# One tile first through every layer, three tiles beside its experts, and half of its value rows mixed by TensorE

## The chip, the core and the metric

The kernel runs on one core of a Trainium2 chip. The metric is the device time of one execution in microseconds (us). A core has TensorE for matrix products (PE in the profile; PEld is its weight load), VectorE (DVE), ScalarE (ACT), GpSimd (POOL), which here issues the gathers by row number, and SyncE (SP), which issues most other transfers. Each engine runs its own instructions in the order of the program, and they meet at semaphores.

## What is computed

One decoder layer over 512 tokens of 1024 numbers in float32, as four tiles of 128 tokens:

```
proj = rms_norm(h) @ w_in            # q, three kinds of k and v, gates, u, v, merge gates
y    = mg0 * (nsa_attention(...) @ w_nsa_out) + mg1 * (chunked_gmlp(u, v) @ w_gmlp_out)
h    = h + y @ w_mix_out
h    = h + memory_cross_attention(rms_norm(h), rms_norm(mem), w_xq, w_xkv, w_xo)
h    = h + peer_ffn(rms_norm(h), w_peer_q, sub_keys, peer_u, peer_v)
out  = rms_norm(h)
# peer_ffn, for each token and each of 8 heads: the 16 best of 16384 experts e, then
#   out += gate[e] * gelu(x . peer_u[e]) * peer_v[e]
```

The attention is causal, so tile t needs the keys and values of tiles 0 to t and nothing of later tiles. Each token needs 128 rows of `peer_u` and 128 of `peer_v`. A gather brings one row for each of the 128 tokens of a tile, 512 KB, and there are 1024 gathers, 256 for each tile.

## The kernel before

The work is cut into a chunk 0, tile 0, and a chunk 1, tiles 1 to 3 (`CHUNKS`). It runs in three parts.

The first part has the norms, the projections and the attention of all four tiles. The projections stream 512 columns, all tokens at once (`product`, L705, and `rows`, L716, where tokens are the weights and 256 columns of a panel stream). The list `FIRST` sets its order, and every engine walks the same list. An attention step (`attend`, L834 on PE) takes one unit (tile, branch, head): scores of unit i, the product with the values of unit i-4, and the turn of the probabilities of unit i-2. The later layers of tile 0, in `items(0)`, are spread between the attention steps: `y` (projections a and b and two merge gates, L877), `mix`, `nx` (norm), `xq`, `xa` (memory attention), `xo`, `np` (norm).

The second part is the experts of tile 0, in 64 groups G of two experts (`GE0`). On DVE a group is one `weigh0` (L1560), two dots (L1555) and two `add_row0` (L1575), which adds a weighted value row to `h`. `topk0` comes once in 8 groups. ACT has the gelu (L1214). POOL gathers U rows three groups ahead and V rows into two buffers, and a V buffer comes free by `row0_added` (L639). The items of chunk 1 stand at the ends of groups, in `BESIDE`, which `interleaved()` (L151) makes from a table of costs. PE, ACT and DVE all take them from there. PE waits for nothing of the group but `project0` and `scores0`, once in 8 groups.

The third part is the experts of tiles 1 to 3, in 96 groups of four. DVE has the dots, ACT builds a diagonal matrix of the weights (L1204), and PE multiplies it with the V rows and sums in PSUM (`mix1`, L1018). The queries and scores of chunk 1 for its first three heads (`q1`, `s1`; L967, L979) stand at the end of the second part and need `pw`, one buffer of 1152 KB loaded for each head.

Weights come in panels of 1 MB into the slots `W` (L567 on SP): a slot's next panel is issued when the last product on the one before is done. Products go round 8 banks of PSUM in the first part and 6 in the second (`psum_turns`, L168). Lines that the prediction names besides: L949 `project0`, L1110 and L1118 exponential and copy of an attention step on ACT, L1128 the sigmoid of `y`, L1239 the copy of the normed tile 1 that the third part's first dot waits for, L1409 and L1427 the first and last DVE instruction of an attention step.

Of the kernel before, what the change touches and what calls it, by code (L numbers as in the profile page):

```python
# [34 lines left out]
CHUNKS = [(0, 1), (1, NT - 1)]  # L35
N1 = NT - 1
# [18 lines left out]
BESIDE_FROM, BESIDE_GROUPS = 2, 62  # L55
PROJECT_AT, SCORES_AT, TOPK_AT = 0, 3, 4

NSLOT = 4


def chunk_panels(ch):

    out = []
    for c in range(KD):
        if c % 4 == 0:
            out += [((ch, "nsa_out", c // 4), 0), ((ch, "gmlp_out", c // 4), 1)]
        out.append(((ch, "merge", c), 2 + c % 2))
    rest = [(ch, "mix", j) for j in range(4)] + [(ch, "xq", j) for j in range(4)] + [(ch, "xo", j) for j in range(4)]
    return out + [(p, i % NSLOT) for i, p in enumerate(rest)]

PRE = ([("q", j) for j in range(2)] + [("kvc", j) for j in range(2)] + [("kT",), ("vsw",)] +
       [("v", j) for j in range(2)] + [("w1k", j) for j in range(2)] + [("w1v", j) for j in range(2)] +
       [("u", j) for j in range(2)] + [("xkv", j) for j in range(8)])
PANELS = [(p, (i + 2) % NSLOT) for i, p in enumerate(PRE)] + chunk_panels(0) + chunk_panels(1)


def source_panel(name):  # L80

    if not isinstance(name[0], int):
        return PRE.index(name)
    _, key, j = name
    first = {"nsa_out": 0, "gmlp_out": 2, "merge": 4, "mix": 12, "xq": 16, "xo": 20}[key]
    return len(PRE) + first + j


def last_result(panel):

    if isinstance(panel[0], int):
        ch, key, j = panel
        n = CHUNKS[ch][1]
        return {"nsa_out": ("m1", ch, 4 * j + 3), "gmlp_out": ("m1", ch, 4 * j + 3), "merge": ("m1", ch, j),
                "mix": ("mix", ch, j // 2, n - 1), "xq": ("xqt", ch, 2 * j + 1), "xo": ("xo", ch, j // 2, n - 1)}[key]
    key, j = panel[0], panel[1] if len(panel) > 1 else 0
    return {"q": ("q", 2 * j + 1), "kvc": ("kvc", 2 * j + 1), "kT": ("kw",), "vsw": ("vsw", NT - 1),
            "v": ("v", NT - 1), "w1k": ("hid", 0), "w1v": ("hid", 1), "u": ("u", 2 * j + 1),
            "xkv": ("xk", 2 * j + 1) if j < 4 else ("xv", (j - 4) // 2, NM - 1)}[key]


def slot_turns():

    seen, last, out = [0] * NSLOT, [None] * NSLOT, {}
    for name, s in PANELS:
        out[name] = (s, seen[s], last[s])
        seen[s] += 1
        last[s] = name
    return out

NORMS = ([("mix", t) for t in range(NT)] + [("mem", t) for t in range(NM)] +
         [(k, t) for t0, n in CHUNKS for k in "xp" for t in range(t0, t0 + n)])


def items(ch):

    n = CHUNKS[ch][1]
    out = [("y", c) for c in range(KD)]
    out += [it for i in range(n) for it in (("mix", 0, i), ("mix", 1, i), ("nx", i))] + [("nx", n)]
    out += [("xq", c) for c in range(KD)] + [("xa", e) for e in range(XH * n + 3)]
    return out + [it for i in range(n) for it in (("xo", 0, i), ("xo", 1, i), ("np", i))] + [("np", n)]


def item_results(ch, item):

    k, i = item[0], item[1]  # L130
    t0, n = CHUNKS[ch]
    if k == "y":
        return [(r, ch, i) for r in ("a", "b", "m0", "m1")]
    if k in ("mix", "xo"):
        return [(k, ch, i, item[2])]
    if k in ("nx", "np"):
        if i == 0:
            return []
        m = NORMS.index((k[1], t0 + i - 1))
        return [("turn", m, 0), ("turn", m, 1)]  # L140
    if k == "xq":
        return [("xqt", ch, i)]
    out = [("xs", ch, i)] if i < XH * n else []
    if i >= 3 and (i - 3) % n == n - 1:
        out += [("xot", ch, (i - 3) // n, 0), ("xot", ch, (i - 3) // n, 1)]
    if 2 <= i < XH * n + 2:
        out.append(("xpt", ch, i - 2))
    return out


def interleaved():  # L151
# [16 lines left out]
def psum_turns():  # L168


    names = []
    for m in range(NT):
        names += [("turn", m, 0), ("turn", m, 1)]
    names += [("q", c) for c in range(4)] + [("kvc", c) for c in range(4)] + [("ks",), ("kw",)]
    names += [("vsw", t) for t in range(NT)] + [("gates",)] + [("v", t) for t in range(NT)]
    names += [("hid", 0), ("hid", 1)] + [("u", c) for c in range(4)]
    names += [n for m in range(NT, NT + NM) for n in (("turn", m, 0), ("turn", m, 1))]
    names += [n for it in FIRST for n in step_results(it)]
    out, last, used = {}, [None] * 8, [0] * 8
    beside = [n for it in items(1) for n in item_results(1, it)]  # L180
    for group, banks in ((names, 8), (beside, 6)):
        for i, n in enumerate(group):
            b = i % banks
            out[n] = (b, used[b], last[b])
            used[b] += 1
            last[b] = n
        if banks == 8:
            last_before = list(last)
    return out, last_before, last


def units():

    return [(t, br, h) for t in range(NT) for br in (1, 2) for h in range(HEADS)]


PT_LAG, O_LAG = 2, 4


def step_results(it):  # L200

    k, i = it[0], it[1]
    if k == "item":
        return item_results(0, it[1:])
    if k == "cmp":
        return [("kcmp",), ("vcmp",)]
    if k == "c":
        out = [("cs", i, 0), ("cs", i, 1)] if i < NT else []
        out += [("co", i - 2)] if i >= 2 else []
        return out + ([("cpt", i - 1, 0), ("cpt", i - 1, 1)] if 1 <= i <= NT else [])  # L210
    if k == "att":
        nu = len(units())
        return ([("s", i)] if i < nu else []) + ([("o", i - O_LAG)] if i >= O_LAG else []) + \
               ([("pt", i - PT_LAG)] if PT_LAG <= i < nu + PT_LAG else [])
    return [it]
# [18 lines left out]

def first_part():

    cost = {"spatial": 1, "c": 1, "xk": 1, "xv": 2, "att": 2, "ot": 2, "y": 2, "mix": 2, "nx": 5, "xq": 1, "xa": 2,  # L240
            "xo": 2, "np": 5}
    n0 = len(units()) // NT + O_LAG
    out = [("cmp", 0)]
    out += spread([("spatial", t) for t in range(NT)] + [("c", i) for i in range(NT + 2)],
                  [("xk", c) for c in range(KD)], cost)
    out += spread([("att", i) for i in range(n0)], [("xv", j, t) for j in range(2) for t in range(NM)], cost)
    out += spread([("att", i) for i in range(n0, len(units()) + O_LAG)],
                  [("ot", 0)] + [("item",) + it for it in items(0)], cost)
    return out + [("ot", t) for t in range(1, NT)]


FIRST = first_part()
# [35 lines left out]
def hybrid_block(nc, x, mem, gains, w_panels, w_gates, cmp_pe, cmp_b1, cmp_w2, ln_gb, ws_t, bs, peer_w,  # L288
                 peer_u, peer_v, out):
    ctx = ExitStack()  # L290
    with ctx:
# [184 lines left out]
        def unit_no(ch, e):  # L476
            return XH * CHUNKS[0][1] * ch + e + 1
# [1234 lines left out]
```

## Time and profile before

| | |
|---|---|
| median of 3 runs | 2073.26 us (2073.09 to 2081.83) |
| the profiled execution | 2075.64 us, of which its span is 2073.6 |
| busy of the span | PE 1659.0, DVE 1237.5, POOL 1036.4, ACT 514.7 us |
| start of the first dot of the second part | 525.2 us |
| start of the first dot of the third part | 1081.8 us |
| HBM read | 636.21 MB, 308 GB/s over the span |

Times are microseconds from the start of the span. A row of the timeline shows start, length, engine, line and operation, out<-in, and how often it follows on itself; a float32 matmul leaves two records, so 8 steps over the contraction are x16. In brackets stands the idle time of the engine ahead of it and what ended it. Busy PE counts overlapping records once, and `PEclk` is the share of full speed that TensorE's clock was granted.

### The profile page before, as it was taken

How to read it: one execution, taken by the hardware profiler on the slowest of the kernel's cores; microseconds unless marked ns; L12 is line 12 of the kernel's file. 1: busy time of each engine (PE TensorE's matmuls, PEld its weight loads, DVE VectorE, ACT ScalarE, POOL GpSimd, SP SyncE). 2: the span in 40 equal slices, each digit the busy share in tenths (PEclk: the TensorE clock that was granted, in tenths of full speed). 3: DMA queues.
4: the chain of work that ended last, by engine and by line, in shares of the span. 5: the costliest groups of instructions: out<-in, count | busy, mean ns of one | idle time of the engine just before them, and what ended most of it. 6: DMA issues, size and time to landing. Idle time of an engine off the chain costs nothing.

```text
span 2073.6 us, 18168 instructions
## 1 busy us (share of the span) xinstructions
PE 1659.0 (80%) x5664; PEld 972.0 (47%) x5664; DVE 1237.5 (60%) x3151; ACT 514.7 (25%) x1203; POOL 1036.4 (50%) x1071
## 2 busy tenths in 40 slices
PE   7999999898889829573459998778777778778786
PEld 3586888677555715362234444333232333333232
DVE  1121342344759776879838666766676677667744
ACT  2030235343122121412113222322222122222211
POOL 0000000000646556546657777777777777777772
PEclk9989999899999959786679999999999898999998
DMA  6222133322888898868889999999999999999995
GB/s 260 73 91 102 61 119 139 160 82 104 339 325 309 335 354 325 306 216 315 299 308 378 420 420 420 419 419 420 420 419 420 419 419 420 420 419 420 419 420 205
DMA packets 163103, 639.53 MB, mean 308 GB/s; under 512 B 18368, under 2 KB 18624, under 8 KB 152000
## 3 DMA queue, kind: packets, MB, share of 16 engines
q0 software_dynamic: 147456, 536.94, 65.4%
q1 hardware_dynamic: 14400, 92.00, 11.6%
q10 hardware_dynamic: 1152, 9.44, 1.2%
q8 instruction: 46, 0.75, 0.1%
q14 instruction: 49, 0.40, 0.0%
HBM read 636.21 MB, written 2.10 MB: 308 GB/s over the span
## 4 chain that ended last, share of the span: by engine, by line
DMA 21%; POOL 10%; PE 9%; DVE 5%; issue 4%; ACT 1%; ACTq 0%; SPq 0%; DVEq 0%; POOLq 0%
DMA U<-peer_u_dram,row_no 13%; DMA V<-peer_v_dram,row_no 7%; PE bank L1018 6%; POOL U L615 5%; POOL V L615 5%; DVE U L1555 3%; PE bank L967 3%; DMA pw<-peer_w_dram 1%; PE bank L979 0%; DVE h L1644 0%; DVE hot L1533 0%; DVE hot L1531 0%; DVE sel L1535 0%; ACT L1041 0%; DVE h L1575 0%
## 5 line engine op out<-in xcount | busy, mean ns | idle before, releaser
L1018 PE MATMUL bank<-V,diag 128*128 128x512 f32 x1520 | 733.8, 640 | 180.7 <-DMA V<-peer_v_dram,row_no 179.8
L615 POOL DMA_INDIRECT V<-peer_v_dram,row_no x512 | 519.2, 1014 | 311.4 <-DVE h L1575 159.8
L615 POOL DMA_INDIRECT U<-peer_u_dram,row_no x512 | 504.0, 984 | 178.6 <-issue 129.6
L1555 DVE CUSTOM_DVE_ANT_0 U<-U,bank 128x1024 f32<-128x1024 f32 x384 | 445.8, 1217 | 244.1 <-DMA U<-peer_u_dram,row_no 216.1
L1018 PEld LDWEIGHTS bank<-V,diag 128*128 128x128 f32 x1520 | 302.7, 204 | 601.5 <-issue 355.8
L620 POOL COPY row_no<-eidx 128x16 uint32<-128x16 uint32 x32 | 9.2, 289 | 494.7 <-DVE eidx L1538 494.5
L705 PE MATMUL bank<-hnT,W 128*128 128x384 f32 (+2 forms) x736 | 215.3, 453 | 8.0 <-DVE yT L1439 6.3
L1555 DVE CUSTOM_DVE_ANT_0 U<-U,hp 128x1024 f32<-128x1024 f32 x128 | 156.3, 1221 | 30.1 <-DMA U<-peer_u_dram,row_no 29.9
L1575 DVE SCALAR_TENSOR_TENSOR h<-V,wgt,h 128x1024 f32<-128x1024 f32 x128 | 164.6, 1286 | 9.9 <-DMA V<-peer_v_dram,row_no 9.4
L705 PEld LDWEIGHTS bank<-hnT,W 128*128 128x128 f32 x736 | 123.3, 196 | 97.3 <-issue 64.1
L1204 ACT ACTIVATE diag<-ident,wgt 128x128 f32<-128x128 f32 x380 | 121.3, 390 | 116.3 <-PE bank L1018 106.7
L1244 ACT ACTIVATE gel<-dot 128x4 f32<-128x4 f32 x96 | 19.7, 205 | 472.6 <-DVE dot L1555 472.3
L967 PE MATMUL bank<-hnX,pw 128*128 128x384 f32 x256 | 96.9, 537 | 45.5 <-DMA pw<-peer_w_dram 24.8
L967 PEld LDWEIGHTS bank<-hnX,pw 128*128 128x128 f32 x256 | 53.4, 212 | 88.1 <-DMA pw<-peer_w_dram 26.5
L1214 ACT ACTIVATE gel<-dot 128x2 f32<-128x2 f32 x64 | 13.0, 203 | 262.6 <-DVE dot L1555 262.5
L1560 DVE TENSOR_TENSOR wgt<-gel,gate 128x4 f32<-128x4 f32 (+1 forms) x160 | 26.3, 164 | 83.8 <-ACT gel L1244 70.1
L716 PE MATMUL bank<-W,yT 128*128 128x256 f32 x256 | 61.9, 407 | 11.8 <-DMA W<-w_panels_dram 11.8
L705 PE MATMUL bank<-hnX,W 128*128 128x128 f32 (+1 forms) x256 | 59.9, 394 | 12.6 <-issue 12.6
L1110 ACT ACTIVATE pr<-sm,nmax 128x128 f32<-128x128 f32 (+3 forms) x64 | 35.9, 561 | 107.0 <-DVE nmax L1413 102.8
L716 PEld LDWEIGHTS bank<-W,yT 128*128 128x128 f32 x256 | 52.4, 206 | 20.2 <-issue 12.1
L716 PE MATMUL bank<-W,xoT 128*128 128x256 f32 x256 | 58.2, 389 | 0.7 <-DVE xoT L1475 0.7
L855 PEld LDWEIGHTS bank<-vsw,pt 128*128 128x128 f32 x320 | 42.2, 197 | 31.7 <-issue 30.2
(206 smaller groups left out, 1813.7 us busy)
## 6 DMA issues: line engine op xcount, KB each, us to landing
W<-w_panels_dram SPq DMA_DIRECT2D x70, 1024.0 KB, 6.8
pw<-peer_w_dram SPq DMA_DIRECT2D x8, 1152.0 KB, 8.1
pw<-peer_w_dram ACTq DMA_DIRECT2D x8, 1152.0 KB, 7.5
U<-peer_u_dram,row_no POOLq DMA_INDIRECT x512, 12.2
V<-peer_v_dram,row_no POOLq DMA_INDIRECT x512, 12.2
gain<-gains_dram SPq DMA_DIRECT2D x5, 512.0 KB, 9.9
h<-x_dram SPq DMA_DIRECT2D x4, 512.0 KB, 6.6
out_dram<-hp SPq DMA_DIRECT2D x4, 512.0 KB, 6.5
```

The lines of the kernel that those rows point to most:

```text
L615: pool.indirect_dma_start(dst, None, table, bass.IndirectOffsetOnAxis(ap=row_no[:, slot, e:e + 1], axis=0)).then_inc(signal, 16)
L705: mm = pe.matmul(dst, w(k), act(k), start=(k == 0), stop=(k == k_tiles - 1))
L716: mm = pe.matmul(dst[:, n * 256:(n + 1) * 256], act(k), w[:, k, :], start=(k == 0), stop=(k == KD - 1))
L855: mm = pe.matmul(dst[:, 0:DK], pt[:, u % 3, kb * P:(kb + 1) * P], vsw[:, kb, br - 1, g * DK:(g + 1) * DK], start=(kb == 0), stop=(kb == t))
L967: mm = pe.matmul(bank[:, PROJ1, 0:N1 * P], pw[:, k, p * P:(p + 1) * P], hnX[1][:, k, :], start=(k == 0), stop=(k == KD - 1))
L1018: mm = pe.matmul(bank[:, OUT1[i] + n, :], diag1[:, g % 2, j, :], V1[g % VG][:, j, n * 512:(n + 1) * 512], start=(k == 0 and j == 0), stop= ...
L1110: act.activation(pr[:, i % 4, 0:n], sm[:, i % 3, 0:n], ACT.Exp, bias=nmax[:, i:i + 1], scale=DK_SCALE, accum_out=rsum[:, i:i + 1]).then_in ...
L1204: ins = act.activation(diag[:, slot, j, :], ident[:], ACT.Copy, scale=wgt[:, e0 + j:e0 + j + 1])
L1244: act.activation(gel[:, k * GE:(k + 1) * GE], dot[:, k * GE:(k + 1) * GE], ACT.Gelu)\
L1555: ins = dve.tensor_tensor_reduce(out=u_rows[j], in0=u_rows[j], in1=act_rows, scale=1.0, scalar=0.0, op0=ALU.mult, op1=ALU.add, accum_out=d ...
L1560: dve.tensor_tensor(wgt[:, es], gel[:, es], gate[:, slot, es], ALU.mult).then_inc(signal, 1)
L1575: dve.scalar_tensor_tensor(out=h[:, 0, :], in0=V0[:, G % VG0, j, :], scalar=wgt[:, e:e + 1], in1=h[:, 0, :], op0=ALU.mult, op1=ALU.add).th ...
```

## The change

Chunk 0 now goes alone through all layers: its projections stream 128 columns. The memory's keys and values, the merge gates of tile 0 (`mg`) and the norms of tiles 1 to 3 fill the list `FIRST`. All else of chunk 1, projections and attention too, is in `SECOND` and stands beside tile 0's experts. So 14 panels are loaded a second time. `BESIDE` has four places in a group instead of one, and starts at group 0. Products beside experts go round five banks. Chunk 1's projections have three slots for panels.

Of the two value rows of a group, DVE adds the first; the second is weighed by a diagonal matrix on ACT (`diagonal0`) and summed by PE in banks 4 and 5 (`mix0`), with one addition to `h` at the end. `mix0(G-1)` stands behind the second place of group G, and the buffer of a second V row comes free by `v0_used`.

```diff
-BESIDE_FROM, BESIDE_GROUPS = 2, 62
+BESIDE_GROUPS = 62
...
+def second_part():
+    out = projections(1) + [("cmp", 1)] + compression(1) + attention(1)
+    return out + [("ot", 1, t) for t in tiles_of(1)] + [("y", 1, c) for c in range(KD)] + memory_part(1)
...
-    cost = {"y": 12, "mix": 7, "nx": 2, "xq": 5, "xa": 3, "xo": 8, "np": 4, "q1": 4, "s1": 4, "t1": 20}
-    seq = list(items(1))
+    cost = {"q": 6, "kvc": 6, "ks": 6, "kw": 6, "vsw": 4, "gates": 6, "v": 8, "vn": 5, "hid": 8, "u": 6, "cmp": 2,
+            "spatial": 3, "c": 6, "att": 3, "ot": 2, "y": 17, "mix": 8, "norm": 4, "xq": 6, "xa": 3, "xo": 8,
+            "q1": 6, "s1": 2, "t1": 18}
+    seq = list(SECOND)
...
+    for part, banks in ((FIRST, range(8)), (SECOND, (0, 1, 2, 3, 6))):
...
+                        at_least(pool, (row0_added, v0_used)[j], G - VG0)
...
+            def mix0(G):
+                pe.wait_ge(v0_loaded[G % VG0], 16 * GE0 * (G // VG0 + 1))
+                pe.wait_ge(diag0_ready, G + 1)
+                for n in range(2):
+                    mm = pe.matmul(bank[:, OUT0 + n, :], diag0[:, G % 2, :],
+                                   V0[:, G % VG0, 1, n * 512:(n + 1) * 512], start=(G == 0), stop=(G == ALL0 - 1))
+                mm.then_inc(v0_used, 1)
...
+            for G in range(ALL0):
+                beside(BESIDE[G][0])
+                if G:
+                    diagonal0(G - 1)
+                beside(BESIDE[G][1])
+                act.wait_ge(dots0_done, (G + 1) * GE0)
+                act.activation(gel[:, e:e + GE0], dot[:, e:e + GE0], ACT.Gelu).then_inc(gelu0_done, 1)
+                beside(BESIDE[G][2])
...
```

How the order moves, first on PE where the second part begins. `L949`/`L1001` is `project0`, `L957`/`L1009` is `scores0`. Before, the end of tile 3's attention and then the items of `y`:

```order
L855 MATMUL bank<-vsw,pt 128x64 x8
L870 MATMUL bank<-ident,otok 128x128 x12
L949 MATMUL bank<-hnX_51,pw 128x128 x16
L957 MATMUL bank<-pw,pq_146 128x128 x2
L949 MATMUL bank<-hnX_51,pw 128x128 x16
L705 MATMUL bank<-oT,W_53 128x384 x4
L705 MATMUL bank<-uT,W_54 128x384 x4
L705 MATMUL bank<-hnT,W_55 128x384 x16
```

Now:

```order
L752 MATMUL bank<-ident,hp_133 128x128 x8
L1001 MATMUL bank<-hnX_51,pw 128x128 x16
L1009 MATMUL bank<-pw,pq_136 128x128 x2
L1001 MATMUL bank<-hnX_51,pw 128x128 x16
L759 MATMUL bank<-hnT,W_80 128x384 x16
L759 MATMUL bank<-hnT,W_81 128x384 x16
L1040 MATMUL bank<-V_154,diag_165 128x512 x2
L759 MATMUL bank<-hnT,W_82 128x384 x16
```

The norm's turn stands right ahead of the experts' first product, chunk 1's projections follow, and `mix0` (L1040) stands among them.

Second, on PE at the items of `y`. Before, one follows the other with nothing of a group between:

```order
L705 MATMUL bank<-oT,W_53 128x384 x4
L705 MATMUL bank<-uT,W_54 128x384 x4
L705 MATMUL bank<-hnT,W_56 128x384 x16
L705 MATMUL bank<-oT,W_53 128x384 x4
L705 MATMUL bank<-uT,W_54 128x384 x4
L705 MATMUL bank<-hnT,W_55 128x384 x16
L949 MATMUL bank<-hnX_51,pw 128x128 x16
```

Now one or two `mix0` stand between any two of them:

```order
L759 MATMUL bank<-hnT,W_82 128x384 x16
L1040 MATMUL bank<-V_154,diag_165 128x512 x2
L759 MATMUL bank<-qT_87,W_80 128x384 x4
L759 MATMUL bank<-uT_89,W_81 128x384 x4
L759 MATMUL bank<-hnT,W_85 128x384 x16
L1040 MATMUL bank<-V_154,diag_165 128x512 x4
L759 MATMUL bank<-qT_87,W_80 128x384 x4
L759 MATMUL bank<-uT_89,W_81 128x384 x4
L759 MATMUL bank<-hnT,W_82 128x384 x16
```

Third, on DVE in tile 3's attention (`L1469` to `L1487` is one step; `ISA` with a column of `rmax` or `dot` reads the accumulator). Before, steps follow on each other:

```order
L1409 ISA sm,rmax<-bank,causal 128x384
L1409 ISA rmax 128x1
L1413 TENSOR_SCALAR nmax<-rmax 128x1
L1419 RECIPROCAL coef<-rsum 128x1
L1420 TENSOR_TENSOR coef<-coef,gates 128x1
L1427 SCALAR_TENSOR_TENSOR otok<-bank,coef,otok 128x64
L1409 ISA sm,rmax<-bank,causal 128x384
```

Now dots (L1636) and the one row added (L1655) stand between them:

```order
L1641 TENSOR_TENSOR wgt<-gel,gate 128x2
L1636 ISA U_0_151,dot<-U_0_151,hp_133 128x1024
L1636 ISA dot 128x1
L1469 ISA sm_99,rmax<-bank,causal 128x512
L1469 ISA rmax 128x1
L1473 TENSOR_SCALAR nmax<-rmax 128x1
L1479 RECIPROCAL coef<-rsum 128x1
L1480 TENSOR_TENSOR coef<-coef,gates 128x1
L1487 SCALAR_TENSOR_TENSOR otok_93<-bank,coef,otok_93 128x64
L1655 SCALAR_TENSOR_TENSOR h<-V_154,wgt,h 128x1024
```

So PE, ACT and DVE now meet in every group, at the attention's items and at `mix0`.

## Rows read from the trace of the kernel before

**Rows 1.** The page: busy time of the engines, then PE and its clock in 40 slices.

```profile
PE 1659.0 (80%) x5664; PEld 972.0 (47%) x5664; DVE 1237.5 (60%) x3151; ACT 514.7 (25%) x1203; POOL 1036.4 (50%) x1071
...
PE   7999999898889829573459998778777778778786
...
PEclk9989999899999959786679999999999898999998
```

**Rows 2.** Busy time by stretch: length, PE, PEld, DVE, ACT, POOL, PEclk, DMA share, GB/s.

```profile
0.00:525.20 525.20, 493.27 (x2540) 375.18 (x2541) 153.25 (x599) 154.76 (x348) 9.86 (x22) 0.94 0.33 120
525.20:673.00 147.80, 132.39 (x445) 80.11 (x443) 113.29 (x219) 35.78 (x59) 81.92 (x75) 0.94 0.87 330
673.00:1081.80 408.80, 241.41 (x940) 175.12 (x940) 308.87 (x628) 90.13 (x182) 230.06 (x202) 0.77 0.83 307
1081.80:2073.60 991.80, 791.94 (x1740) 341.63 (x1740) 662.09 (x1707) 234.05 (x614) 714.55 (x774) 0.93 1.00 405
```

**Rows 3.** The page's groups: value rows added by DVE, diagonals built by ACT.

```profile
L1575 DVE SCALAR_TENSOR_TENSOR h<-V,wgt,h 128x1024 f32<-128x1024 f32 x128 | 164.6, 1286 | 9.9 <-DMA V<-peer_v_dram,row_no 9.4
...
L1204 ACT ACTIVATE diag<-ident,wgt 128x128 f32<-128x128 f32 x380 | 121.3, 390 | 116.3 <-PE bank L1018 106.7
```

**Rows 4.** Timeline of PE: products of 128, 256, 384, 512 and 62 columns.

```profile
298.14 3.74 PE L705 MATMUL bank<-hnT,W 128*128 128x128 f32 x32
...
246.16 7.17 PE L716 MATMUL bank<-W,mnT 128*128 128x256 f32 x32
...
655.20 2.75 PE L705 MATMUL bank<-oT,W 128*128 128x384 f32 x8
...
660.36 10.48 PE L705 MATMUL bank<-hnT,W 128*128 128x384 f32 x32
...
1104.38 7.03 PE L1018 MATMUL bank<-V,diag 128*128 128x512 f32 x16
...
138.52 7.25 PE L764 MATMUL bank<-blk,W 128*128 128x62 f32 x64
```

**Rows 5.** Timeline: one attention step of tile 3 on DVE, ACT and PE.

```profile
439.84 0.69 DVE L1409 CUSTOM_DVE_ANT_0 sm<-bank,causal 128x512 f32<-128x512 f32 x1
...
440.76 0.72 ACT L1110 ACTIVATE pr<-sm,nmax 128x512 f32<-128x512 f32 x1 [0.70 <-DVE nmax L1413]
...
440.99 1.12 PE L845 MATMUL bank<-ksT,qT 64*128 64x512 f32 x2
441.03 0.28 DVE L1427 SCALAR_TENSOR_TENSOR otok<-bank,coef,otok 128x64 f32<-128x64 f32 x1
...
441.49 0.57 ACT L1118 ACTIVATE pt<-bank 128x512 f32<-128x512 f32 x1
442.04 0.88 PE L855 MATMUL bank<-vsw,pt 128*128 128x64 f32 x6
...
442.76 0.61 PE L863 MATMUL bank<-ident,pr 128*128 128x128 f32 x4
```

**Rows 6.** Timeline of DVE: first instruction of two groups with nothing beside them.

```profile
1020.92 0.15 DVE L1560 TENSOR_TENSOR wgt<-gel,gate 128x2 f32<-128x2 f32 x1
...
1025.67 0.19 DVE L1560 TENSOR_TENSOR wgt<-gel,gate 128x2 f32<-128x2 f32 x1
```

**Rows 7.** Timeline of ACT: a table load and the instruction behind it.

```profile
656.58 1.28 ACT L1128 ACT_TABLE_LOAD   x1
...
657.88 0.87 ACT L1128 ACTIVATE sg<-bank 128x384 f32<-128x384 f32 x2
```

**Rows 8.** Timeline: from the first `project0` to the first dot.

```profile
504.09 3.81 PE L949 MATMUL bank<-hnX,pw 128*128 128x128 f32 x32 [0.95 <-issue]
...
525.19 1.22 DVE L1555 CUSTOM_DVE_ANT_0 U<-U,hp 128x1024 f32<-128x1024 f32 x1 [7.39 <-DMA U<-peer_u_dram,row_no]
```

**Rows 9.** Timeline: the end of the second part, to the third part's first dot.

```profile
1042.24 8.07 PE L967 MATMUL bank<-hnX,pw 128*128 128x384 f32 x16 [18.32 <-ACT pq L1191]
...
1081.82 1.22 DVE L1555 CUSTOM_DVE_ANT_0 U<-U,bank 128x1024 f32<-128x1024 f32 x1 [28.00 <-ACT bank L1239]
```

More of the change, by code:

```diff
@@ L74 @@
[L74 to L86, printed above, removed]
@@ L102, in slot_turns @@
[L102 to L117, printed above, removed]
-    n = CHUNKS[ch][1]
[L122 to L125, printed above, removed]
@@ L168, in psum_turns @@
[L168 to L189, printed above, removed]
@@ L192, in units @@
[L192 to L215, printed above, removed]
+UNITS = [(t, br, h) for t in range(NT) for br in (1, 2) for h in range(HEADS)]
@@ new lines, with tiles_of, projections @@
+PER_TILE = len(UNITS) // NT
+PT_LAG, O_LAG = 2, 4
+NORM_SETS = {"mix0": [("mix", 0)], "mem": [("mem", t) for t in range(NM)], "mix1": [("mix", t) for t in range(1, NT)]}
+for ch, (t0, n) in enumerate(CHUNKS):
+    for k in "xp":
+        NORM_SETS[f"{k}{ch}"] = [(k, t) for t in range(t0, t0 + n)]
+NORMS = [m for s in NORM_SETS.values() for m in s]
+def tiles_of(ch):
+    t0, n = CHUNKS[ch]
+    return range(t0, t0 + n)
+def projections(ch):
+    out = [("q", ch, c) for c in range(4)] + [("kvc", ch, c) for c in range(4)] + [("ks", ch), ("kw", ch)]
+    out += [("vsw", ch, t) for t in tiles_of(ch)] + [("gates", ch)] + [("v", ch, t) for t in tiles_of(ch)]
+    return out + [("hid", ch, 0), ("hid", ch, 1), ("vn", ch)] + [("u", ch, c) for c in range(4)]
@@ new lines, in norms, with compression, attention, memory_part @@
+def norms(s):
+    return [("norm", s, i) for i in range(len(NORM_SETS[s]) + 2)]
+def compression(ch):
+    n = CHUNKS[ch][1]
+    return [("spatial", ch, t) for t in tiles_of(ch)] + [("c", ch, i) for i in range(n + 2)]
+def attention(ch):
+    return [("att", ch, i) for i in range(PER_TILE * CHUNKS[ch][1] + O_LAG)]
+def memory_part(ch):
+    n = CHUNKS[ch][1]
+    x, p = norms(f"x{ch}"), norms(f"p{ch}")
+    out = [("mix", ch, 0, i) for i in range(n)]
+    out += [it for i in range(n) for it in (("mix", ch, 1, i), x[i])] + x[n:]
+    out += [("xq", ch, c) for c in range(KD)] + [("xa", ch, e) for e in range(XH * n + 3)]
+    out += [("xo", ch, 0, i) for i in range(n)]
+    return out + [it for i in range(n) for it in (("xo", ch, 1, i), p[i])] + p[n:]
@@ L235, in first_part @@
 def first_part():
[L240 to L248, printed above, removed]
@@ L249, in first_part @@
-    return out + [("ot", t) for t in range(1, NT)]
-FIRST = first_part()
+    cost = {"spatial": 2, "c": 4, "xk": 4, "xv": 7, "att": 3, "mg": 4, "norm": 3}
+    mem = norms("mem")
+    out = norms("mix0") + projections(0)
+    at = out.index(("gates", 0))
+    out = out[:at] + mem[:2] + out[at:] + mem[2:] + [("cmp", 0)]
+    out += spread(compression(0), [("xk", 0, c) for c in range(KD)], cost)
+    fill = [("xv", 0, j, t) for j in range(2) for t in range(NM)]
+    fill = spread(fill, norms("mix1"), cost)
@@ L993, in _ @@
                     scores0(hd + 1)
-                for it in BESIDE[G]:
+                for part, it in [(part, it) for part in range(5) for it in (BESIDE[G] + [[]])[part] + [None]]:
+                    if it is None:
+                        if G and part == 1:
+                            mix0(G - 1)
+                        continue
                     if it == ("q1", 0, 0):
```

1166 lines of the change are left out of this document (640 added, 526 removed).

## The prediction, made before the changed kernel was run

> **What bounds the kernel now.** I read the 40 slices of the page first. Counted from 0, PE has 8 or 9 tenths up to slice 13, swings between 2 and 9 in slices 14 to 20 (726 to 1089 us), has 9 after it and then near 7 [rows 1]. Next I cut the busy times at the two first dots [rows 2]. After 1081.8 the DMA engines are 1.00 busy at 405 GB/s, and this stretch of 991.8 us is bound by its gathers. Tiles 1 to 3 keep all of them, so it stays as it is. The time is therefore decided by when the third part's first dot can start. Ahead of it PE is busy 493.3 + 132.4 + 241.4 = 867 us of 1081.8 and idle for 215. Most of the idle time, 167 us, lies in 673 to 1081.8. There DVE is busy 309 of 409 us, the DMA engines 0.83, and PE's clock is granted at 0.77, against 0.94 where PE is dense. No engine fills that stretch: items wait for DVE's groups and groups for V and U rows.
>
> The dense stretch is 525.2 to 673, the items of `y`: PE busy 132 of 148 us at 0.94, because one `y` follows the other with no wait on the groups.
>
> **What the change does to the work.** PE's work ahead of the third part:
>
> - `mix0` is added, 64 times 4 records of 512 columns. Sixteen such records take 7.03 us [rows 4], so 1.75 us each time and 112 us in all.
> - The compression's products `hid` stream panel columns, however few tokens there are. They come twice now. The 64 records that ran undisturbed took 7.25 us [rows 4], and there are two such halves: +15 us.
> - The other projections cost the same in sum. The pitch goes by columns: 32 records take 3.74 us at 128, 7.17 at 256 and 10.48 at 384 columns [rows 4], which is 0.117, 0.112 a 128 columns and 0.109. Splitting 512 columns as 128 + 384 adds nothing.
>
> The sum is 867 + 127 = 994 us of PE work ahead of the third part. Since nothing after 1081.8 changes, **the kernel is faster only if PE's idle time ahead of the third part falls from 215 to under 88 us**.
>
> DVE loses 64 of the 128 added rows at 1.286 us [rows 3], 82 us. ACT gains 64 diagonals at 0.39 us [rows 3], 25 us, hidden where ACT is idle. The 14 extra panels are 14.7 MB. In the second part they come beside tile 0's rows, 256 gathers or 134 MB. Before, the DMA engines moved 307 to 330 GB/s there and 405 after it [rows 2], so at 405 the 134 + 50 MB (chunk 1's 38 panels and the `pw` of the queries) take 454 us of the 886 that I come to below: the transfers are hidden, at a price of up to 15 us where a panel comes late.
>
> **First part, tile 0 alone.** A 1 MB panel is 32 records: 3.7 us for one tile's tokens, 7.2 for the memory's 256, 10.5 for three tiles [rows 4]. At full clock PE's work is then: projections 54 (10 panels of 3.7, `hid` 14.5, gates 2.3); turns, compression and spatial 11; memory keys and values 55 (8 panels of near 7); attention of 16 units 14; merge gates 29 (8 panels); `y`, `mix`, `xq` and `xo` 14 each (4 panels); memory attention 6; norms' turns 3; `project0` 4. That is 232 us. On top come about 13 us for the first load, 7 us for each of the two late norms that nothing covers now (before, other tiles' attention did), 10 for memory attention with one tile's steps only, 5 at attention and panels, and 20 for lowered clock behind those gaps: 62. So the first `project0` starts near 294 instead of 504.1. From there to the first dot is 21.1 us, queries, top-k and gathers in a row [rows 8], and none of it is touched. First dot: 315, 210 us earlier than before.
>
> **Second part, chunk 1 beside tile 0's experts.** PE's work at full clock, item by item: chunk 1's own 509 (projections 126, compression 17, attention 85, `ot` and `y` 126, `mix`, `xq` and `xo` 41 each, memory attention 25, norms 7), `project0` and `scores0` 33, early queries 35, `mix0` 110: 687 us. With the first part's 232 that is 919, 75 less than 994, because the 867 us of busy time hold products at lowered clock: 241.4 us at 0.77 [rows 2] alone are 55 us more than at full. DVE alone would need 64 groups of 4.75 us before [rows 6], now with one added row less 4.75 - 1.2 = 3.6 with nothing beside it, so DVE does not bound this part in sum; the meeting of the engines does. By stage, in groups G:
>
> - G0 to 11, projections: 126 + 21 for twelve `mix0` + 6 for experts' queries = 153 of PE. Three slots have to take fourteen 1 MB panels in this time beside the gathers, for which I add 12 us (0 to 30), and 6 at the groups' joints: **171**. That is 14.2 us a group; DVE needs 3.6 of it.
> - G12 to 28, compression and attention. Four steps stand in a group. Tile 3's step is 1.5 us on DVE (439.84 to 441.31), 1.3 on ACT (440.76 to 442.06) and 2.4 on PE (440.99 to 443.37), less some 0.2 by which the records overlap [rows 5]. Over tiles 1 to 3, with 256 to 512 columns, the mean is 1.77 on PE, near 1.4 on DVE and 1.2 on ACT. A middle group is then 7.1 + 1.75 + 0.5 = 9.3 us on PE, 3.6 + 5.5 = 9.1 on DVE, and on ACT 4.8 + 0.4 + 0.2 plus two table loads of 1.28 us [rows 7], as gelu and exponential alternate: 8.0. Three engines so evenly loaded that wait on each other in each step don't overlap fully; I take 2.5 us of waits in a group, 11.8 in all: 17 x 11.8 = **200**.
> - G28 to 39, `y`. The item takes 15.6 us on PE (655.20 to 670.84) [rows 4] and has one or two `mix0` behind it. Eight items with 12 `mix0` and the queries are 148. Where before a `y` followed a `y`, now `mix0` waits for the dots, then the gelu behind the sigmoid with its two table loads (2.56), `weigh0` and the diagonal. Each is short; 3 us for each of eight items is what PE doesn't hide: **172**.
> - `mix` and the norm 80, `xq` 53, memory attention 54, `xo` and the norm 80, early queries 28. Their PE work is 62, 49, 33, 62 and 25: 64 us of gaps over 21 groups, 3 us in each, where the same items idled PE 167 us in 409 before [rows 2].
> - The tail, from the first head's queries on: before, 1042.24 to 1081.82 [rows 9], 40 us of `pw` loads and query products; I take 48, since `mix0` and the last groups lie between.
>
> That makes 171 + 200 + 172 + 295 + 48 = 886. The third part's first dot comes at 315 + 886 = **1201**, and PE's idle time before it is 1201 - 994 = 207 us, if as much runs at lowered clock as before: hardly less than 215, because the 210 us that tile 0 gains at the start are spent beside its experts, where PE, ACT and DVE meet in each group and not once in a while.
>
> **A rule weighed against the rows.** At `y`, ACT loads a table from 656.58 for 1.28 us, and the sigmoid starts at 657.88 [rows 7], so a switch costs 1.3 us here. The Trainium skill, "ScalarE: Activation LUTs", section "What ACT_TABLE_LOAD costs", adds to the load a drain of about 1380 ns, 2.66 us a switch. With that, an estimate from that page, the attention stage's some 34 switches would be 47 us dearer if none were hidden. The row shows no such drain, and the measurement decides.
>
> **Sum.** 1201 + 991.8 + 2.0 for what lies around the span (2075.64 against 2073.6) = 2195. The profiled execution is 2.4 us above the median, so the median should be near **2190**.
>
> **Rivals.** *PE runs dense* (other side). If the products beside experts run as `y` did at 600 to 670, PE's idle time falls under 88 us, at 60 to 994 + 60 + 992 + 2 = 2048, and the kernel is faster. For it: the y stretch, with 15 us idle in 148, and a first part that gives the experts' gathers 210 us of head start. Against it: 64 `mix0` and 52 attention steps that wait for a DVE shared with dots, and PE busy 241 of 409 us in the very stretch whose pattern now covers all. It decides at 88 us.
>
> *Meetings cost more than I take.* ACT's table loads don't hide, an attention group takes 14.5 us (+46), and the clock stays at the 0.77 of [rows 2] over the second part's products (+40): 2276.
>
> *Half the gaps go.* Attention steps fill what groups leave and the other way round, PE idles 104 to 150 us: 2090 to 2140.
>
> *The parts cancel.* Idle time at 80 to 98 us: 2063 to 2083, no measurable change. Its room is narrow.
>
> **Chances.** My forecast, 2140 to 2250: 0.65. Dearer meetings: 0.13. Half the gaps: 0.12. Dense PE: 0.07. Cancelling: 0.03. The unknown costs are the waits in an attention group (1 to 5 us by 17), the gaps per `y` (0 to 6 us by 8) and the lowered clock (0 to 40 us). The range 2090 to 2260 takes in the half case and leaves out dense PE, cancelling and most of the dear case, about 0.2. Less than 0.5%, 10 us, can't be told from no change: faster 0.07, same 0.03, slower 0.90.
>
> **What the profile after will show.** The first dot near 315 tests the first part; if it comes at 350, the late norms and one-tile memory attention were dearer. PE busy near 995 ahead of the third part tests the work. The third part's first dot near 1201 tests the sum, and its length of 992 the claim that nothing changes there. In attention groups of near 11.8 us no engine should be over 0.85 busy; in `y` groups PE should wait for `diag` some 3 us before `mix0`. A PEclk of 0.9 or more in the second part with groups near 9.5 us in attention would prove the dense rival, 0.77 and 14.5 us the dear one. A wait for `W` over 2 us in each panel of G0 to 11 would make the three slots the cause.

## The result and the profile after

The changed kernel takes 2178.84 us (median of 4 runs, 2172.4 to 2183.97), the one before 2073.18 us. The ratio is 1.0505, with a 95% interval of 1.0455 to 1.0555: slower by 105 us. The profiled execution took 2183.97 us, of which its span is 2182.2.

The page of the changed kernel, the lines that answer to [rows 1]:

```profile
PE 1817.9 (83%) x6288; PEld 1081.2 (50%) x6288; DVE 1164.4 (53%) x3104; ACT 558.4 (26%) x1296; POOL 1019.3 (47%) x1072
...
PE   7999879887898988797876999977777877777886
...
PEclk9899989785899999999988999999898999999898
```

Busy time by stretch as in [rows 2]: the three parts, then groups 0 to 11 (projections), 12 to 28 (compression and attention) and 29 to 39 (`y`):

```profile
0.00:302.10 302.10, 263.59 (x1651) 241.91 (x1652) 69.79 (x251) 82.81 (x177) 9.68 (x23) 0.92 0.54 205
302.10:1184.20 882.10, 761.23 (x2899) 496.75 (x2897) 432.02 (x1148) 241.63 (x505) 288.81 (x268) 0.90 0.60 211
1184.20:2182.20 998.00, 793.07 (x1740) 342.51 (x1740) 662.58 (x1708) 233.92 (x614) 720.86 (x783) 0.93 1.00 407
302.10:473.00 170.90, 160.98 (x608) 115.66 (x606) 65.16 (x146) 23.30 (x55) 51.82 (x49) 0.86 0.66 235
473.00:704.90 231.90, 200.13 (x908) 126.22 (x908) 158.14 (x540) 107.97 (x231) 78.01 (x72) 0.85 0.56 189
704.90:861.90 157.00, 140.99 (x430) 80.16 (x431) 59.09 (x126) 34.50 (x55) 46.15 (x43) 0.96 0.57 205
```

The first dot comes at 302.1 instead of 525.2, the third part's first dot at 1184.2 instead of 1081.8. That is 102 us, and it is nearly the whole loss. PE is busy 263.6 + 761.2 = 1024.8 us ahead of it and idle for 159. The third part takes 998.0 against 991.8 us. In all profiles with `mix0` it took 996 to 999, in all without it 992 to 995; which of its gathers this comes from was not tried.

What PE waited for in the second part (line waited for and who released it; us in total, times, longest):

```profile
PE bank L1040 <- ACT diag L1292: 61.7, 29, 12.5
PE bank L984 <- DVE xpn L1559: 11.4, 3, 9.2
PE bank L752 <- DVE xn L1377: 10.5, 1, 10.5
```

Half of PE's 121 us of idle time there is one wait: `mix0` for its diagonal. The groups of the page that answer to [rows 3]:

```profile
L1040 PE MATMUL bank<-V,diag 128*128 128x512 f32 x256 | 144.5, 694 | 61.7 <-ACT diag L1292 61.7
...
L1655 DVE SCALAR_TENSOR_TENSOR h<-V,wgt,h 128x1024 f32<-128x1024 f32 x64 | 81.9, 1279 | 0.2
```

`mix0` shows 144.5 us of busy time where 112 were estimated. A quiet group on DVE takes 3.91 us, from 1135.55 to 1139.46, not 3.6: with one row fewer to add, `weigh0` now stands waiting for the gelu.

```profile
1135.55 0.15 DVE L1641 TENSOR_TENSOR wgt<-gel,gate 128x2 f32<-128x2 f32 x1
...
1139.46 0.16 DVE L1641 TENSOR_TENSOR wgt<-gel,gate 128x2 f32<-128x2 f32 x1 [0.27 <-ACT gel L1305]
```

### The profile page after: what moved, and what is told of

It reads as the page before. It is cut to its first block and busy times, and to the rows that moved or that the text cites. A ratio compares the mean times of both kernels' runs of the same rounds, so it can differ in the third digit from the quotient of the medians.

```text
span 2182.2 us, 19619 instructions
## 1 busy us (share of the span) xinstructions
PE 1817.9 (83%) x6288; PEld 1081.2 (50%) x6288; DVE 1164.4 (53%) x3104; ACT 558.4 (26%) x1296; POOL 1019.3 (47%) x1072
## 5 line engine op out<-in xcount | busy, mean ns | idle before, releaser
L1083 PE MATMUL bank<-V,diag 128*128 128x512 f32 x1520 | 735.9, 642 | 189.6 <-DMA V<-peer_v_dram,row_no 189.5
L664 POOL DMA_INDIRECT V<-peer_v_dram,row_no x512 | 510.1, 996 | 675.6 <-DVE h L1655 375.5
L1083 PEld LDWEIGHTS bank<-V,diag 128*128 128x128 f32 x1520 | 304.2, 205 | 611.4 <-issue 356.1
L1636 DVE CUSTOM_DVE_ANT_0 U<-U,bank 128x1024 f32<-128x1024 f32 x384 | 445.8, 1217 | 221.1 <-DMA U<-peer_u_dram,row_no 221.1
L759 PE MATMUL bank<-hnT,W 128*128 128x128 f32 (+1 forms) x960 | 218.6, 389 | 0.8 <-issue 0.8
L1040 PE MATMUL bank<-V,diag 128*128 128x512 f32 x256 | 144.5, 694 | 61.7 <-ACT diag L1292 61.7
L759 PEld LDWEIGHTS bank<-hnT,W 128*128 128x128 f32 x960 | 150.7, 198 | 66.3 <-issue 5.5
L1636 DVE CUSTOM_DVE_ANT_0 U<-U,hp 128x1024 f32<-128x1024 f32 x128 | 156.0, 1220 | 7.0 <-DMA U<-peer_u_dram,row_no 6.9
L1040 PEld LDWEIGHTS bank<-V,diag 128*128 128x128 f32 x256 | 50.9, 214 | 114.8 <-issue 110.7
L1019 PE MATMUL bank<-hnX,pw 128*128 128x384 f32 x256 | 88.4, 501 | 10.7 <-DMA pw<-peer_w_dram 9.0
L1655 DVE SCALAR_TENSOR_TENSOR h<-V,wgt,h 128x1024 f32<-128x1024 f32 x64 | 81.9, 1279 | 0.2
L1536 DVE TENSOR_TENSOR yT<-bank,sg 128x128 f32<-128x128 f32 (+1 forms) x16 | 6.8, 425 | 114.8 <-ACT sg L1216 111.2
L1544 DVE TENSOR_TENSOR h<-bank,h 128x512 f32<-128x512 f32 x16 | 11.1, 692 | 102.2 <-PE bank L769 102.2
L791 PE MATMUL bank<-blk,W 128*128 128x14 f32 (+1 forms) x256 | 52.6, 382 | 5.8 <-DMA W<-w_panels_dram 5.8
```

The lines of the kernel that those rows point to most:

```text
L664: pool.indirect_dma_start(dst, None, table, bass.IndirectOffsetOnAxis(ap=row_no[:, slot, e:e + 1], axis=0)).then_inc(signal, 16)
L759: mm = pe.matmul(dst, w(k), act(k), start=(k == 0), stop=(k == k_tiles - 1))
L791: mm = pe.matmul(cols_c, w[k // 8][:, k % 8, c * P:(c + 1) * P], blk[:, i, k, :, lo:hi], start=(k == 0), stop=(k == BLOCK // 2 - 1))
L1019: mm = pe.matmul(bank[:, PROJ1, 0:N1 * P], pw[:, k, p * P:(p + 1) * P], hnX[1][:, k, :], start=(k == 0), stop=(k == KD - 1))
L1040: mm = pe.matmul(bank[:, OUT0 + n, :], diag0[:, G % 2, :], V0[:, G % VG0, 1, n * 512:(n + 1) * 512], start=(G == 0), stop=(G == ALL0 - 1))
L1083: mm = pe.matmul(bank[:, OUT1[i] + n, :], diag1[:, g % 2, j, :], V1[g % VG][:, j, n * 512:(n + 1) * 512], start=(k == 0 and j == 0), stop= ...
```

## The experiments

My theory was that PE's added work costs. The first rivals: that PE's wait for the diagonal does, that the new order does, or that ACT's table loads do. Ratios are to the kernel before on the same chip.

| kernel | median us | ratio, 95% interval |
|---|---|---|
| changed kernel | 2178.8 | 1.0505 (1.0455 to 1.0555) |
| e1: value rows on DVE | 2102.4 | 1.0156 (1.0113 to 1.0198) |
| e2: narrow `mix0` | 2171.2 | 1.0492 (1.0446 to 1.0538) |
| e3: copy for gelu | 2169.6 | 1.0495 (1.0442 to 1.0547) |
| e7: `mix0` at the group's end | 2137.9 | 1.0285 (1.0233 to 1.0336) |
| e12: e2 and e7 | 2126.7 | 1.0247 (1.0212 to 1.0282) |
| e4: before with `mix0` | 2201.0 | 1.0632 (1.0588 to 1.0677) |
| e6: e4 with `mix0` at the end | 2130.8 | 1.0248 (1.0194 to 1.0303) |
| e8: e4 with narrow `mix0` | 2177.5 | 1.0473 (1.0419 to 1.0526) |
| e5: e1 and unread records | 2091.3 | 1.0091 (1.0063 to 1.0119) |
| e10: e5 and other costs | 2070.8 | 0.9975 (0.9960 to 0.9990) |
| e11: before, other banks | 2075.4 | 1.0004 (0.9987 to 1.0022) |
| e9: e11 and unread records | 2092.3 | 1.0087 (1.0061 to 1.0112) |

### e1: both value rows on DVE

```diff
-                        if G and part == 1:
-                            mix0(G - 1)
...
-                    if G and j == 0:
-                        add_row0(G - 1)
+                    if G:
+                        add_row0(G - 1, j)
```

> The changed kernel with both value rows of a group added by DVE again: no mix0, no diagonal0. My theory (PE's added work is what costs, and the rearrangement alone is worth something, since PE's idle time beside the experts fell): the 64 mix0 leave 144.5 us of busy PE and 62 us of PE's waits for the diagonal, DVE gets 82 us back and takes 20 to 60 of it on the path in the attention and top-k groups. Time 2179 - 150 = 2030 us (2000 to 2060), faster than the kernel before. Rival 1 (the rearrangement itself costs, mix0 mostly stands where PE would idle): 2120 to 2180. Rival 2 (the two cancel, the rearrangement is worth nothing): 2060 to 2085.

2102 us. `mix0` costs 76 of the 105 us and the new order 29. None of the three ranges holds it: my 150 us for `mix0` were twice too much, and the order alone is no gain. By stage, the projections get shorter by 19 us, `y` by 31, the later groups by 27 together, and the attention groups, with 17 `mix0` fewer, nothing at all:

```profile
454.00:685.90 231.90, 201.42 (x837) 136.44 (x836) 177.74 (x557) 106.02 (x215) 77.56 (x71) 0.68 0.58 195
```

231.9 us in both kernels, PE busy 201 and 200, but its clock is 0.68 in e1 and 0.85 with `mix0`. The timeline of PE in e1 shows how. These are steps of tile 2, back to back:

```profile
581.97 1.65 PE L863 MATMUL bank<-kwT,qT 64*128 64x384 f32 x2
583.55 1.54 PE L873 MATMUL bank<-vsw,pt 128*128 128x64 f32 x6
584.88 0.85 PE L881 MATMUL bank<-ident,pr 128*128 128x128 f32 x3
585.66 1.65 PE L863 MATMUL bank<-kwT,qT 64*128 64x384 f32 x2
```

The same step in the changed kernel, behind a `mix0` that ran at half clock (596.25, 3.62 us for four records that take 1.88 at full):

```profile
585.17 0.88 PE L875 MATMUL bank<-vsw,pt 128*128 128x64 f32 x6
591.89 0.88 PE L883 MATMUL bank<-ident,pr 128*128 128x128 f32 x3 [5.84 <-DVE rmax L1469]
592.70 1.65 PE L865 MATMUL bank<-ksT,qT 64*128 64x384 f32 x2
594.27 1.54 PE L875 MATMUL bank<-vsw,pt 128*128 128x64 f32 x6
595.61 0.85 PE L883 MATMUL bank<-ident,pr 128*128 128x128 f32 x3
596.25 3.62 PE L1040 MATMUL bank<-V,diag 128*128 128x512 f32 x4
...
603.08 0.88 PE L875 MATMUL bank<-vsw,pt 128*128 128x64 f32 x6
603.80 0.50 PE L883 MATMUL bank<-ident,pr 128*128 128x128 f32 x3
604.23 0.91 PE L865 MATMUL bank<-kwT,qT 64*128 64x384 f32 x2
605.07 0.88 PE L875 MATMUL bank<-vsw,pt 128*128 128x64 f32 x6
605.79 0.50 PE L883 MATMUL bank<-ident,pr 128*128 128x128 f32 x3
606.21 0.91 PE L865 MATMUL bank<-kwT,qT 64*128 64x384 f32 x2
```

A step takes 3.69 us at 1.2 GHz (581.97 to 585.66) and 1.98 at 2.4 GHz (604.23 to 606.21). In the changed kernel PE idled for 5.84 us, while `topk0` held DVE, its clock fell to half, and it was back a few microseconds after `mix0`. In e1 it fell behind an idle time of 1.15 us at 512, and stayed down for some 100 us, though PE was idle only once in them, for 2.21 us:

```profile
513.30:608.50 95.20, 92.85 (x275) 56.78 (x275) 75.45 (x265) 52.20 (x114) 31.32 (x31) 0.50 0.57 186
```

It came back in the 32 records of the next `project0`, from 608.50 on.

### e2: mix0 with an eighth of its columns

```diff
+                cols = 512 if G in (0, ALL0 - 1) else 64
...
-                    mm = pe.matmul(bank[:, OUT0 + n, :], diag0[:, G % 2, :],
-                                   V0[:, G % VG0, 1, n * 512:(n + 1) * 512], ...)
+                    mm = pe.matmul(bank[:, OUT0 + n, 0:cols], diag0[:, G % 2, :],
+                                   V0[:, G % VG0, 1, n * 512:n * 512 + cols], ...)
```

> The changed kernel with mix0 streaming 64 columns in place of 512 in all groups but the first and the last, with the same waits, diagonals and signals. It leaves out seven eighths of the second row's sum. My theory (PE's streaming time costs): about 110 us of streaming goes, 90 to 125 us with what runs at lowered clock, so 2055 to 2090. Rival (the wait for the diagonal costs, not the work: PE would wait where it now works): 2120 to 2170.

2171 us, just above the rival's range: 95 us of streaming went, and 8 us came of it. My theory falls. PE's busy time in the second part fell only from 761 to 733 us, since the clock fell with the work, and its wait for the diagonal grew from 61.7 to 66.6 us. The attention groups became longer:

```profile
460.30:704.20 243.90, 215.20 (x908) 150.87 (x908) 159.01 (x541) 110.38 (x231) 78.62 (x72) 0.67 0.54 185
```

### e3: no gelu in tile 0's experts

```diff
-                act.activation(gel[:, e:e + GE0], dot[:, e:e + GE0], ACT.Gelu)...
+                act.activation(gel[:, e:e + GE0], dot[:, e:e + GE0], ACT.Copy)...
```

> The changed kernel with a copy in place of the experts' gelu of tile 0, so that ACT need not change tables for it. It leaves out the gelu of tile 0's dots. At least 35 of the 76 table loads of the second part go (the gelus'), and most of the loads of what followed a gelu. My theory (loads lie beside PE's work, and each costs its own 1.28 us at most): 5 to 30 us less, 2150 to 2174. Rival (ACT's switches are in the path of every attention group and every y, or cost 2.66 us each as the Trainium skill states, ScalarE: Activation LUTs, What ACT_TABLE_LOAD costs): 60 to 100 us less, 2080 to 2120.

2170 us, 9 less, as my theory has it, though the runs of both overlap (2165.0 to 2178.1 here, 2172.4 to 2184.0 for the changed kernel). 61 of the 76 table loads of the second part are gone, 78 us of ACT's busy time, and nearly all of them were hidden. In the changed kernel such a load looks as in [rows 7]:

```profile
697.62 1.28 ACT L1216 ACT_TABLE_LOAD   x1 [13.20 <-PE bank L759]
698.92 0.49 ACT L1216 ACTIVATE sg<-bank 128x384 f32<-128x384 f32 x1
```

The next instruction starts 1.30 us behind the load's start. By the drain of about 1380 ns that the Trainium skill adds to a load ("ScalarE: Activation LUTs", section "What ACT_TABLE_LOAD costs"), the sigmoid would have started at 700.3, an estimate from that page. The trace does not agree, here as in [rows 7].

### e4, e6 and e8: mix0 in the old order

e4 adds `mix0` to the kernel before. Nothing else moves but the banks, which cost nothing by themselves (e11 below):

```diff
+                if G:
+                    mix0(G - 1)
                 for it in BESIDE[G]:
```

> The kernel before with nothing moved but the second value row: ACT's diagonal, mix0 at the start of the next group's items, one addition at the end, experts' query and scores in one bank, five banks for products beside experts. My theory (the part of PE's work that finds PE idle is free: the old second part had 183 us of idle PE in 557, and DVE busy 309 of 409 us after 673 loses 82 us): mix0's 112 to 145 us mostly hide, the wait of y for mix0 costs, and DVE's groups are shorter: 2050 to 2095. Rival (PE's added work costs here as in the changed kernel, where it costs some 100 or more): 2150 to 2200.

2201 us, 128 more than before, although DVE lost 74 us of work in the second part. What PE waited for there:

```profile
PE bank L993 <- ACT diag L1227: 116.5, 53, 10.2
PE bank L993 <- DMA V<-peer_v_dram,row_no: 17.6, 5, 6.1
```

In the kernel before, PE's items depend on nothing in the group. With `mix0` ahead of them, each item stands behind the last group's dots, gelu, weights and diagonal. e6 puts `mix0` behind the items, e8 makes it narrow and leaves it where e4 has it.

```diff
                 for it in BESIDE[G]:
                     ...
+                if G:
+                    mix0(G - 1)
```

> The kernel of e4 (the kernel before with mix0, 2201 us) with mix0 of the last group behind the group's items on PE in place of ahead of them. e4's PE waited 117 us for the diagonal, 53 times, and 18 us for V. Theory W (the wait at the head of PE's items is what mix0 costs there): the wait shrinks to below 40 us, and the time to 2090 to 2130. Theory R (the V buffer comes free later instead, and the gathers of V rows pass the wait on): 2180 to 2220. Theory P (the streaming work is what costs): no change, 2195 to 2205.

2131 us, just above what theory W gave: 70 of the 128 us were the place. PE's waits in e6:

```profile
PE bank L993 <- ACT diag L1227: 36.9, 14, 9.4
PE bank L993 <- DMA V<-peer_v_dram,row_no: 19.6, 4, 7.1
```

The wait for the diagonal fell by 80 us. V rows did not take its place.

> The kernel of e4 with mix0 streaming 64 columns in place of 512 in all groups but the first and the last, all waits kept. It leaves out seven eighths of the second row's sum. Theory W (the wait is the cost): 2185 to 2205. Theory P (the streaming work is, as PE is busier by 137 us in e4's second part than in that of the kernel before): 2090 to 2130.

2177 us: the streaming is worth 24 us, more than theory W gives it and far less than theory P, and the result lies between their ranges. PE waited 145 us for the diagonal instead of 117.

### e7 and e12: mix0 later in the changed kernel

```diff
-                        if G and part == 1:
+                        if G and part == 3:
                             mix0(G - 1)
```

The place moves from behind the second to behind the fourth part of a group's items (the expectation counts them wrongly).

> The changed kernel with mix0 of the last group behind the third place of a group's items in place of behind the first... that is two places later. PE waited 62 us for the diagonal in 29 places. Theory W (that wait costs): it halves at least, 2130 to 2165. Theory R (V rows come later by as much and DVE waits for them): 2170 to 2200.

2138 us, 41 less. The wait for the diagonal is nearly gone:

```profile
PE bank L1040 <- ACT diag L1292: 12.9, 7, 6.9
```

> e2 and e7 together: mix0 two places later in the group and streaming 64 columns in place of 512, which leaves out seven eighths of the second row's sum. It closes a square: 2179 us with neither, 2171 narrow alone, 2138 later alone. Theory A (what PE streams there is given back as clock in the attention groups, so the work is nearly free whether or not PE waits for the diagonal): 2125 to 2145, with a clock of 0.70 or less in attention. Theory B (in e2 the narrow records only turned into waiting for the diagonal; with the wait gone their time is gained too): 2060 to 2110.

2127 us: 11 less than e7, in the range of theory A. With the wait gone, taking the streaming away still gains little, as the attention groups lose time by it, with their clock down to 0.68 again. First e7, then e12:

```profile
467.00:683.80 216.80, 189.86 (x905) 119.61 (x903) 157.19 (x541) 107.36 (x231) 80.72 (x71) 0.88 0.60 201
```

```profile
457.70:694.00 236.30, 209.30 (x905) 147.56 (x903) 158.32 (x541) 109.67 (x231) 78.15 (x72) 0.68 0.57 187
```

In the other groups of the second part e12 gains 28 us, so there the streaming does cost, and in the attention groups it gives 20 of them back.

### e5: work that nobody reads

To test the clock alone, e5 is e1 with four 512-column records in each of groups 12 to 28:

```diff
+            def warm():
+                for n in range(2):
+                    pe.matmul(bank[:, OUT0 + n, :], ident[:], hp0[:, n * 512:(n + 1) * 512], start=True, stop=True)
...
+                        if 12 <= G < 29 and part == 1:
+                            warm()
```

> The kernel of e1 (2102 us) with four matmul records of 512 columns more in each of the groups 12 to 28, into two banks that nothing reads, with no wait for the group: 17 x 1.75 = 30 us of work at full clock that no result needs. In e1 these groups took 232 us at a granted clock of 0.68, in the changed kernel with mix0's work in the same place also 232 us at 0.85. Theory A (PE's clock sets this stage: what mix0 streams there comes back as clock): the clock rises to 0.85 or more, the stage gets shorter by 10 to 40 us, 2060 to 2092. Theory B (the added records cost their time, the equal 232 us are chance): 15 to 30 us longer, 2115 to 2135.

2091 us, 11 less than e1, at the edge of theory A's range. The ten runs lie between 2085.6 and 2101.4 us, so the profiled one, 2086.6, is among the shortest. By stage hardly anything else moved (groups 29 to 39 take 125.5 us in both), and the attention groups fell from 231.9 to 217.3 us at a clock of 0.88:

```profile
455.20:672.50 217.30, 188.86 (x902) 120.01 (x901) 177.07 (x557) 104.39 (x215) 78.32 (x70) 0.88 0.62 208
```

In 25 us of the attention groups PE is busy without a gap in e1 at half clock, and in e5 at full. First e1, then e5:

```profile
574.60:599.60 25.00, 25.00 (x75) 15.48 (x75) 16.25 (x58) 12.03 (x26) 7.11 (x9) 0.50 0.45 148
```

```profile
574.00:599.00 25.00, 25.00 (x137) 15.92 (x136) 20.98 (x66) 15.43 (x33) 9.13 (x8) 1.00 0.55 171
```

75 records against 137 in the same length of time; e5 is further on with its steps there, and its count has unread records in it.

### e9 and e11: the same in the kernel before

e11 is the kernel before with the experts' queries and scores in one bank and five banks beside the experts; e9 adds `warm()` at the start of groups 12 to 63.

> The kernel of e9 without the added records: the kernel before with the experts' query and scores in one bank and five banks in place of six for products beside experts. It is the base for e9, and tells what this part of the change costs alone. Expected by all: within 6 us of the kernel before, 2067 to 2079.

> The kernel before, both value rows on DVE, with the bank layout of e4 and four matmul records of 512 columns into unread banks at the start of each of the groups 12 to 63. In the kernel before these groups run at granted clocks of 0.66 to 0.92. Theory A (the clock falls behind PE's gaps and takes time wherever PE is waited for): clock up to 0.85 or more in each stage, 8 to 25 us less than the same without them, 2050 to 2066. Theory B (this part is set by DVE and the meeting of engines, and the records stand ahead of products that others wait for): no change or up to 15 us more, 2073 to 2090.

e11 takes 2075 us: the banks cost nothing. e9 takes 2092, 17 more and just above the range of theory B. Its clock rose in the stages as theory A says, in groups 12 to 28 from 0.82 to 0.92, and that stage did not get shorter (148.9 and 150.5 us); PE idles there for 51 of 149 us in e11. In groups 29 to 39 the records cost 11 us. They stand there between the products of the memory attention's queries (`xq`), which PE runs without a gap and, but for the first of them, at full clock already. First e11, then e9:

```profile
777.00:864.70 87.70, 69.33 (x252) 44.95 (x252) 69.34 (x146) 23.74 (x51) 49.30 (x44) 0.84 0.83 311
```

```profile
779.50:878.10 98.60, 83.93 (x288) 50.71 (x289) 69.07 (x146) 23.27 (x51) 50.09 (x44) 0.90 0.75 274
```

### e10: a version as fast as the kernel before

e5 with other costs in the table, so that attention, norms and memory attention take fewer groups and the other items more, and with `warm()` in groups with those items:

```diff
-            "spatial": 3, "c": 6, "att": 3, "ot": 2, "y": 17, "mix": 8, "norm": 4, "xq": 6, "xa": 3, "xo": 8,
+            "spatial": 3, "c": 5, "att": 2.25, "ot": 2, "y": 17, "mix": 8, "norm": 3, "xq": 6, "xa": 2, "xo": 8,
```

> The kernel of e5 (2091 us; value rows on DVE, four unread records in each attention group) with lower costs for attention, norms and memory attention in the table, so that attention takes 11.5 groups in place of 13.5, and the records also in groups with norms and memory attention. Theory (the products' stages are PE's, 0.93 or more busy, and can take more groups at no cost, while attention groups are DVE's and PE's): attention's stage loses 2 groups of DVE's 5 us, 10 to 20 us in all, and the late stages some: 2065 to 2083. Rival (each group has a fixed price of meetings that moves with it, or the records cost in the late stages): 2088 to 2100.

2070.8 us, ratio 0.9975 (0.9960 to 0.9990): 108 us less than the changed kernel, and 4 less than the kernel before, which is no more than just outside the interval. So the new order, with DVE adding both rows and with records that nobody reads, need not cost anything. That it is better than the old one is not shown, as the kernel before was not tried with other costs. Which of the two edits gave how much of the 20 us below e5 was not separated.

## Why the prediction held, and where its steps missed

It said 2190 us, 2090 to 2260, slower; measured are 2179. The direction held, and so did the sum of PE's work and idle time as the thing that decides. The reason given for it held in part: the meetings of the engines do cost (e7), but PE's idle time fell from 215 us to 159 and did not stay near 207. That the total came so near is luck in part: its terms missed by more, with opposite signs.

- **First part.** Predicted first dot 315, measured 302.1. PE was busy for 264 us, at a clock of 0.92, where 232 and 20 for lowered clock stood; it was idle for 38, where 63 stood (42 in named gaps and 21 behind the first `project0`).
- **PE's work ahead of the third part.** 994 predicted, 1025 busy: 158 us more than before in place of 127. Two terms were mis-sized. `mix0` shows 144.5 us of busy time for 112, as part of it ran at half clock. `hid` shows 52.6 us for its two passes after 21.1 for one, so 31 more in place of 15. All else took 18 us less than before.
- **Idle time.** 207 predicted, 159 measured. This miss and that of the work have opposite signs, so the sum of both, 1184, came nearer to 1201 than its terms did.
- **Groups 0 to 11.** 171 predicted, 170.9 measured, of which PE was busy for 161 where 153 stood.
- **Attention, groups 12 to 28.** 200 predicted (17 x 11.8), 232 measured. Groups 13 to 27 took 177.7 us, 11.85 each, but not in the way forecast:

```profile
496.10:673.80 177.70, 164.15 (x760) 104.09 (x760) 128.30 (x442) 99.19 (x214) 66.33 (x62) 0.84 0.54 176
```

PE is busy 0.92 of this time, where no engine should have been over 0.85, and idle for 0.9 us a group; its busy time is 10.9 us a group where 9.3 at full clock stood. The step that failed is "I take 2.5 us of waits in a group": lowered clock took the larger part of that time. That both come to 11.8 is luck. The mean covers groups of 8.4 us at full clock (17 and 18) and of 17 us (14, 20 and 24). The 32 us too many lie in groups 12 and 28. Group 12 took 23.1 us, with most of PE's longest wait for the diagonal, 12.5 us. Group 28 took 31.1, with a wait of 7.0 for `qT` and with the first item of `y` in it. The prediction counts group 28 in both of its stages, so `y` took 157 us in groups 29 to 39 where 172 stood.

- **The late stages.** 295 predicted, 274 measured, and 48.6 for the tail where 48 stood. With 32 more in attention, 15 less in `y` and 21 less here, the second part took 882 us for 886.
- **Quiet groups on DVE.** 3.6 us forecast, 3.91 measured, for the wait for the gelu shown above.
- **The third part.** Predicted unchanged at 991.8, measured 998.0.
- **"Faster only if PE's idle time falls under 88 us".** As arithmetic it stands: 159 us were idle. As a cause it is too simple, since it takes `mix0`'s 112 us of streaming as the price. e2 took seven eighths of it away for 8 us, e12 for 11, because a part of what went came back as lowered clock. The 105 us are made up otherwise. 41 are the place of `mix0` ahead of items that need nothing from it (e7; 70 in the old order). Some 35 are the rest of `mix0`, from e7 to e1: by stage `mix0` costs 46 us outside the attention groups and 4 in the third part, and saves 15 in the attention groups, where the clock is 0.88 with it and 0.68 without. How much of this is streaming and how much waits was not separated. 29 are the new order (e1). Of these, e5 shows 11 to be clock in the attention groups; no run names the cause of the other 18, but e10 does without them.
- **`y` waits for its diagonal.** Predicted some 3 us before `mix0`; in groups 29 to 39 PE waited for it 8 times, at most 2.9 us, 18.2 us in all.
- **The dense rival** took the old stretch of `y` as its support. PE was dense again, busy 200 of 232 us in the attention groups, but at a clock of 0.85: dense PE does not mean a fast PE. **The dear rival**'s lowered clock of 0.77 did not come over the whole part (0.90), but in stretches at half.

## What to carry to other kernels

Ask of each instruction that is put into an engine's queue what it waits for and what stands behind it: the same four records cost 70 us less behind the items than ahead of them. Before counting work as time, look at the clock of the stretch where it stands; there, taking work away may give nothing. Here adding unread work won 11 us where PE ran without a gap at half clock. It lost 17 us in the old order, where PE idled for other engines or already ran at full clock. An order in a table of costs may have to be set anew when the items in it change: new costs and further unread records together took 20 us less.

## What the runs showed of the hardware

TensorE was granted half clock for 25 us in which the profile shows it busy without a gap (e1, 574.6 to 599.6, 0.50), on attention steps of 64 to 384 columns. With four 512-column records in each group of such steps it was granted 1.00 (e5, 574 to 599). In these attention groups the clock fell behind an idle PE: for 5.84 us in the changed kernel, for 12.94 and for 1.15 in e1. It rose behind `mix0` in the changed kernel and in `project0` in e1. The Trainium skill, "TensorE: Matmul & The Clock Gate", section "Part 1: The HAM clock gate (the "warmup" mystery)", says that the default state is throttled and that activity releases the throttle. The falls and rises agree with it. But the 25 us at 0.50 show that PE's busy share does not tell the clock, so `PEclk` has to be read beside it.
